# Routing coefficients of paired experts posted by one-hot matmuls to partition and tile, with look-ups masked four tiles at a time

## The diff under test

The partner's name is split into its partition (`place_p`) and its tile (`place_k`). `post` multiplies a one-hot matrix of partitions with a one-hot matrix of the 64 tiles that holds the coefficient, so that it lands in the host's own partition and tile, and the second look-up is gone. In the first look-up VectorE masks four tiles with one operation (`cut`) and ScalarE sums each (`sum_up`). In every unit, unit 0 included, a pick whose partner has a later name is now the guest. The work on unit n moves into the `hidden` passes of unit n+1, for n = 0, 1 and 2, and the places in `beside` move with it. Buffers change accordingly (`gates` is 128 x 64, `posts` lies on `claims`). The allocations and the list of semaphores are left out of the diff.

```diff
@@ -682,35 +682,31 @@
                         m = pe.transpose(tr[:, group % 2, P * q:P * q + P], hot_a[:, 4 * group + q, :], ident)
                     m.then_inc(first_turned, 1)
 
-            def look_up(unit, again=False):
-
-                if again:
-                    pe.wait_ge(gates_ready, unit + 1)
-                else:
-                    pe.wait_ge(table_ready, 1)
-                for group in range(4):
-                    n = n_look(unit, group, again)
+            def look_up(unit, lo=0, hi=4):
+
+                pe.wait_ge(table_ready, 1)
+                for group in range(lo, hi):
+                    n = 4 * unit + group
                     if n < 2:
                         pe.wait_ge(ln_set, 8)
                     else:
                         pe.wait_ge(look_read, n - 1)
-                    if not again:
-                        pe.wait_ge(first_t_ready, 4 * unit + group + 1)
+                    pe.wait_ge(first_t_ready, n + 1)
                     for q in range(4):
-                        m = pe.matmul(z[:, group % 2, P * q:P * q + P], hot_at[:, 4 * group + q, :],
-                                      (gates if again else table)[:, :], start=True, stop=True)
+                        m = pe.matmul(z[:, group % 2, P * q:P * q + P], hot_at[:, 4 * group + q, :], table[:, :],
+                                      start=True, stop=True)
                     m.then_inc(looked, 1)
 
-            def post_gates(unit):
-
-                pe.wait_ge(gates_weighed, unit + 1)
+            def post(unit):
+
+                pe.wait_ge(posts_ready, unit + 1)
                 if unit == 0:
                     pe.wait_ge(keys_read, UNITS - 1)
                 else:
                     pe.wait_ge(gates_ready, unit)
                 for k in range(TOPK):
-                    m = pe.matmul(yps[:, 0:NKEY], hot_a[:, k, :], claims[:, k, :], start=k == 0, stop=k == TOPK - 1)
-                m.then_inc(gated, 1)
+                    m = pe.matmul(yps[:, 0:UNITS * TOPK], hot_a[:, k, :], posts[:, k, :], start=k == 0, stop=k == TOPK - 1)
+                m.then_inc(posted, 1)
 
             for unit in range(1, UNITS):
                 unit_queries(unit)
@@ -729,14 +725,17 @@
                 claim_experts(unit)
             turn_first(0)
             look_up(0)
-            post_gates(0)
+            post(0)
+            turn_first(1)
+            look_up(1)
+            post(1)
             for b in range(2):
                 pe.matmul(sc[:, b, :], alpha_i[:, :], x1[:, b, :], start=True, stop=False)
             beside = {
-                (0, 3): lambda: (turn_first(1), look_up(1)), (0, 6): lambda: post_gates(1), (0, 8): lambda: look_up(1, True),
-                (0, 15): lambda: turn_first(2), (1, 0): lambda: look_up(2), (1, 2): lambda: post_gates(2),
-                (1, 4): lambda: look_up(2, True),
-                (1, 7): lambda: (turn_first(3), look_up(3)), (1, 9): lambda: post_gates(3), (1, 11): lambda: look_up(3, True),
+                (0, 2): lambda: turn_first(2), (0, 3): lambda: look_up(2, 0, 2),
+                (0, 6): lambda: look_up(2, 2, 3), (0, 7): lambda: look_up(2, 3, 4), (0, 12): lambda: post(2),
+                (0, 15): lambda: turn_first(3), (1, 0): lambda: look_up(3, 0, 2), (1, 1): lambda: look_up(3, 2, 3),
+                (1, 2): lambda: look_up(3, 3, 4), (1, 6): lambda: post(3),
             }
             for unit in range(UNITS):
                 for k in range(TOPK):
@@ -889,9 +888,19 @@
                 for group in range(4):
                     act.wait_ge(first_turned, 4 * unit + group + 1)
                     if unit:
-                        act.wait_ge(looked, n_look(unit - 1, group, unit > 1) + 1)
+                        act.wait_ge(looked, 4 * unit - 3 + group)
                     act.activation(hot_at[:, 4 * group:4 * group + 4, :].rearrange("p k s -> p (k s)"), tr[:, group % 2, :],
                                    ACT.Copy).then_inc(first_t_ready, 1)
+
+            def sum_up(unit):
+
+                for group in range(4):
+                    act.wait_ge(look_cut, 4 * unit + group + 1)
+                    for q in range(4):
+                        k, c = 4 * group + q, P * q
+                        m = act.activation(z[:, group % 2, c:c + P], z[:, group % 2, c:c + P], ACT.Copy,
+                                           accum_out=found[:, unit % 2, k:k + 1])
+                    m.then_inc(look_read, 1)
 
             def table_out():
 
@@ -914,13 +923,11 @@
             unit_exp(3)
             table_out()
             unit_gelu(0)
-            first_out(0)
-            unit_gelu(1)
-            unit_gelu(2)
-            first_out(1)
-            first_out(2)
-            unit_gelu(3)
-            first_out(3)
+            for unit in range(UNITS):
+                first_out(unit)
+                sum_up(unit)
+                if unit + 1 < UNITS:
+                    unit_gelu(unit + 1)
             act.activation(root_warm[:, :], con[:, 0:1], ACT.Sqrt)
             norm_root(2)
 
@@ -1220,79 +1227,70 @@
                 if unit == 0:
                     dve.wait_ge(claimed, UNITS)
                 else:
-                    dve.wait_ge(first_turned, 4 * unit)
-                    dve.wait_ge(gated, unit)
+                    dve.wait_ge(posted, unit)
                 one_hot(hot_a, unit, 0).then_inc(again_ready, 1)
                 link(one_hot(hot_b, unit, 1))
 
-            def read_out(unit, dst, again=False):
-
-                for group in range(4):
-                    n = n_look(unit, group, again)
-                    dve.wait_ge(looked, n + 1)
-                    for q in range(4):
-                        k, c = 4 * group + q, P * q
-                        m = dve.scalar_tensor_tensor(out=z[:, group % 2, c:c + P], in0=z[:, group % 2, c:c + P], scalar=1.0,
-                                                     in1=hot_b[:, k, :], op0=ALU.mult, op1=ALU.mult,
-                                                     accum_out=dst[:, k:k + 1])
-                    m.then_inc(look_read, 1)
-                dve.wait_ge(look_read, n_look(unit, 3, again) + 1)
+            def cut(unit, group):
+
+                dve.wait_ge(looked, 4 * unit + group + 1)
+                bank = z[:, group % 2, :].rearrange("p (q b) -> p q b", q=4)
+                dve.tensor_tensor(bank, bank, hot_b[:, 4 * group:4 * group + 4, :], ALU.mult).then_inc(look_cut, 1)
 
             def decide(unit):
 
-                read_out(unit, found)
-                link(dve.tensor_tensor(other[:, :], found[:, :], names(unit), ALU.subtract))
+                dve.wait_ge(look_read, 4 * unit + 4)
+                link(dve.tensor_tensor(other[:, :], found[:, unit % 2, :], names(unit), ALU.subtract))
                 dve.scalar_tensor_tensor(out=eid[:, :], in0=half_id[:, unit, 0, :], scalar=float(NKEY), in1=half_id[:, unit, 1, :],
                                          op0=ALU.mult, op1=ALU.add)
                 dve.tensor_copy(other_i[:, 0, :], other[:, :])
-                if unit == 0:
-                    dve.tensor_scalar(later[:, :], other[:, :], CLAIM + TOPK * P - 0.5, None, ALU.is_gt)
-                else:
-                    dve.tensor_tensor(later[:, :], other[:, :], names(unit), ALU.is_gt)
+                dve.tensor_tensor(later[:, :], other[:, :], names(unit), ALU.is_gt)
                 link(dve.tensor_scalar(few[:, :], other[:, :], CLAIM + PICKS - 0.5, None, ALU.is_lt))
                 dve.scalar_tensor_tensor(out=paired[:, :], in0=other[:, :], scalar=CLAIM - 0.5, in1=few[:, :],
                                          op0=ALU.is_gt, op1=ALU.mult)
-                dve.tensor_scalar(other_i[:, 1, :], other_i[:, 0, :], T - 1, None, ALU.bitwise_and)
                 link(dve.tensor_tensor(guest[:, :], later[:, :], few[:, :], ALU.mult))
-                dve.tensor_copy(token[:, :], other_i[:, 1, :])
-                dve.tensor_tensor(host[:, :], paired[:, :], guest[:, :], ALU.subtract)
                 dve.scalar_tensor_tensor(out=expert_v[:, unit, :], in0=guest[:, :], scalar=float(ABSENT), in1=eid[:, :],
                                          op0=ALU.mult, op1=ALU.add).then_inc(expert_v_ready, 1)
+                dve.tensor_tensor(host[:, :], paired[:, :], guest[:, :], ALU.subtract)
+                dve.tensor_scalar(other_i[:, 1, :], other_i[:, 0, :], T - 1, None, ALU.bitwise_and)
+                dve.tensor_scalar(other_i[:, 2, :], other_i[:, 0, :], P - 1, None, ALU.bitwise_and)
+                link(dve.tensor_scalar(other_i[:, 3, :], other_i[:, 0, :], 7, None, ALU.logical_shift_right))
+                dve.tensor_copy(token[:, :], other_i[:, 1, :])
+                dve.tensor_copy(place_p[:, :], other_i[:, 2, :])
+                link(dve.tensor_scalar(other_i[:, 4, :], other_i[:, 3, :], UNITS * TOPK - 1, None, ALU.bitwise_and))
+                link(dve.tensor_copy(place_k[:, :], other_i[:, 4, :]))
 
             def send(unit):
 
```

(105 more changed lines are left out.)

## The computation

```python
def _peer_chunk(xc, w_peer_q, sub_keys_1, sub_keys_2, expert_u, expert_v):
    ...
    v1, i1 = lax.top_k(s1, TOPK)
    v2, i2 = lax.top_k(s2, TOPK)
    cand = (v1[..., :, None] + v2[..., None, :]).reshape(C, PEER_HEADS, TOPK * TOPK)
    cidx = (i1[..., :, None] * N_KEYS + i2[..., None, :]).reshape(C, PEER_HEADS, TOPK * TOPK)
    best, pos = lax.top_k(cand, TOPK)
    eidx = jnp.take_along_axis(cidx, pos, axis=-1).reshape(C, PEER_HEADS * TOPK)
    g = jax.nn.softmax(best, axis=-1).reshape(C, PEER_HEADS * TOPK)
    u = expert_u[eidx]
    h = jnp.einsum('cd,ced->ce', xc, u, preferred_element_type=jnp.float32)
    a = (jax.nn.gelu(h, approximate=False) * g).astype(xc.dtype)
    return jnp.einsum('ce,ced->cd', a, expert_v[eidx])
```

## Baseline

| | before |
|---|---|
| time, median of 3 runs (range) | 737.99 us (737.45 to 738.87) |
| the profiled execution's own time | 738.98 us |
| its span on the slowest core (core 1) | 737.2 us |
| spans of the 8 cores | 729.1 to 737.2 us |
| busy PE / DVE / ACT / POOL | 499.1 / 372.7 / 65.2 / 200.6 us |
| bytes of the queue of gathers, q0 (software_dynamic) | 124.92 MB |
| bytes of the queue of weights, q1 | 116.09 MB |
| mean over the span | 328 GB/s |
| DMA engines busy, 40 slices of the span, in tenths | 8999999999999999999999999999999999869994 |
| VectorE busy, the same slices | 0500497411000100249789999999989757640002 |

### Its profile

The page is one execution under the profiler, slowest core; times in us unless marked ns, Lnnn a source line. Parts: engine busy times, 40 slices in busy tenths (PEclk is TensorE's granted clock), DMA queues, the critical chain, the costliest instruction groups (busy, mean ns, idle before and its releaser), DMA issues. The chain is left out here.

```text
span 737.2 us, 6679 instructions; the slowest of 8 cores (729.1 to 737.2 us)
## 1 busy us (share of the span) xinstructions
PE 499.1 (68%) x2604; PEld 221.4 (30%) x2604; DVE 372.7 (51%) x854; ACT 65.2 (9%) x139; POOL 200.6 (27%) x135
## 2 busy tenths in 40 slices
PE   3899998998666766597913035043668579799974
PEld 0122333333111212255602034030444255543211
DVE  0500497411000100249789999999989757640002
ACT  0000012542000010011010001000100000100000
POOL 0000000000000000005383455668855823135400
PEclk9899999999999999897856565566879889999998
DMA  8999999999999999999999999999999999869994
GB/s 241 339 343 337 346 337 338 343 341 340 337 344 343 339 345 339 342 339 342 341 329 342 343 338 337 321 332 339 345 335 341 325 342 343 294 210 325 347 340 156
DMA packets 35221, 241.43 MB, mean 328 GB/s; under 512 B 5186, under 2 KB 5442, under 8 KB 5990
## 3 DMA queue, kind: packets, MB, share of 16 engines
q0 software_dynamic: 18432, 124.92, 49.8%
q1 hardware_dynamic: 16758, 116.09, 46.4%
HBM read 249.78 MB, written 0.52 MB: 340 GB/s over the span
## 5 line engine op out<-in xcount | busy, mean ns | idle before, releaser
L381 POOL DMA_INDIRECT ring<-exp_u,expert x64 | 111.8, 1746 | 288.0 <-DVE expert L1186 209.9
L752 PE MATMUL sc<-ring,spread 128*64 128x512 f32 x512 | 124.0, 633 | 41.7 <-DMA ring<-exp_v,expert_v 41.7
L1305 DVE SCALAR_TENSOR_TENSOR ring<-ring,x 128x2048 f32<-128x2048 f32 x64 | 143.2, 2289 | 11.4 <-DMA ring<-exp_u,expert 11.2
L385 POOL DMA_INDIRECT ring<-exp_v,expert_v x64 | 87.3, 1365 | 83.3 <-PE sc L752 69.5
L415 PE MATMUL z<-ring,xT 128*64 128x512 f32 x384 | 90.6, 602 | 19.9 <-DMA ring<-weights 19.8
L752 PEld LDWEIGHTS sc<-ring,spread 128*64 128x64 f32 x512 | 35.9, 143 | 120.9 <-issue 61.4
L668 PE MATMUL sc<-claims,hot_a 128*128 128x128 f32 x128 | 21.7, 349 | 53.8 <-DVE claims L1203 53.8
L712 PE MATMUL yps<-claims,hot_a 128*128 128x128 f32 x128 | 24.2, 376 | 33.9 <-DVE claims L1203 33.9
L415 PEld LDWEIGHTS z<-ring,xT 128*64 128x64 f32 x384 | 24.4, 136 | 72.3 <-issue 36.9
L415 PE MATMUL z<-ring,mT 128*64 128x512 f32 x128 | 31.0, 604 | 16.2 <-DMA ring<-weights 15.4
L1109 DVE BATCH_NORM_STATS2 bank_stat<-sc 128x6 f32<-128x512 f32 x2 | 1.4, 700 | 72.7 <-PE sc L752 72.6
(11 more groups left out here) (247 smaller groups left out, 528.2 us busy)
## 6 DMA issues: line engine op xcount, KB each, us to landing
ring<-weights SPq DMA_DIRECT2D x108, 1024.0 KB, 33.6
xT<-x_t SPq DMA_DIRECT2D x1, 1152.0 KB, 11.7
ring<-exp_u,expert POOLq DMA_INDIRECT x64, 24.9
ring<-exp_v,expert_v POOLq DMA_INDIRECT x64, 24.7
out<-y SPq DMA_DIRECT2D x2, 256.0 KB, 2.1
xT<-x_t SPq DMA_DIRECT2D x1, 384.0 KB, 3.7
par<-params SPq DMA_DIRECT2D x1, 272.0 KB, 14.3
con<-consts SPq DMA_DIRECT2D x1, 172.0 KB
```

The source lines that it names most:

```text
L381: pool.indirect_dma_start(ring[n % RING][:, :], None, exp_u, bass.IndirectOffsetOnAxis(ap=expert[:, unit, k:k + 1], axis=0)).then_inc(gath ...
L385: pool.indirect_dma_start(ring[n % RING][:, :], None, exp_v, bass.IndirectOffsetOnAxis(ap=expert_v[:, unit, k:k + 1], axis=0), bounds_chec ...
L752: m = pe.matmul(sc[T * e:T * e + T, b, :], spread[:, unit, k, :], w[:, c:c + B], start=False, stop=last)
L1305: dve.scalar_tensor_tensor(out=row, in0=row, scalar=1.0, in1=x2[:].rearrange("p c f -> p (c f)"), op0=ALU.mult, op1=ALU.mult, accum_out=hi ...
```

## Forecast, written ahead of the run

The prediction took the kernel as bound by its gathers, with DMA engines full except in one late hole. It summed 738 - 9.4 - 1.8 + 3.5 = 730.3, stated as 731 us, between 726 and 738 us.

## On the chip

The edit cost 0.97% of the run time.

The changed kernel takes 745.51 us (median of 4 runs, 744.59 to 747.12) against 738.43 us for the kernel before: a ratio of 1.0097, 95% interval 1.0073 to 1.0122. It is 7 us slower. The profiled execution took 747.12 us, and its slowest core is core 3 with a span of 745.3 us.

The account below looks back on a forecast made before the run.

Parts of the forecast that it names:

- The late hole would close, -9.4 us: From 635 to 665 us gathers slow while TensorE holds v slots awaiting VectorE's unit 3 work; claimed closed, -9.4 us.
- Each unit's work becomes shorter, and nothing of unit 3 would hold the ring: Units 1 and 2 run a stage sooner with fewer VectorE passes; only unit 3 stays behind the u tiles, without long holds.
- Fewer rows in unit 0, -1.8 us: Pairs inside unit 0 now allowed; 0.62 MB less to gather, -1.8 us.
- A new, smaller hole of 3 to 4 us: Around 540 us, extra VectorE work among u tiles 1 and 2 nearly exhausts the gathers in flight; charged 3 to 4 us.
- the delay: VectorE's pair work grows from about 18 to 41 us, so it reaches unit 3's first u tile some 23 us later.
- the reserve: Transfers in flight when the gather issued at 520.3 us goes out: about 8 tiles or 22 us, used up almost exactly.
- a way to a slower kernel, of about 740 us: VectorE's cadence drains the ring early, look-ups still hold TensorE at unit 3; over 12 us lost; slower given 0.11.

## Review

### Why the forecast of a faster kernel was wrong

**The main cause.** The kernel is bound by its gathers, and the change made them wait at a new place. VectorE frees a ring slot when it has passed over a u tile. The change put 20 us of pair work per unit between the u tiles of unit 1 and of unit 2, where the kernel before had 18 us in both together; from the first pass over unit 1's u tiles to the first over unit 3's, 41 us beside the 32 passes instead of 18. The pass over the first u tile of unit 3 began at 538.4 us instead of 516.9 us. The median rate of the eight cores fell from 338 to 278 GB/s between 500 and 560 us (10.6 us lost) and from 335 to 307 GB/s between 440 and 500 us (4.9 us). GpSimd waited there three times for VectorE to let a slot go, 4.5, 7.7 and 6.3 us, and never for TensorE, and behind the two longer waits the DMA engines moved nothing for 1.5 to 3 us. Two runs show that it is VectorE's time and its place: about 20 us of idle passes put into the old kernel among the u tiles of unit 2 gave the same 278 GB/s and 750.5 us (ratio 1.0139), and the changed kernel with unit 1's work moved out of that stretch had 340 GB/s there and took 737.5 us (0.9949).

**The late hole would close, -9.4 us: right, and 1.7 us too large.** The rate from 635 to 665 us rose from 205 and 262 to 347 and 344 GB/s. As the median of all cores the gain is 7.7 us between 620 and 680 us; the forecast had taken the slowest core alone.

**Each unit's work becomes shorter, and nothing of unit 3 would hold the ring: half wrong.** The operations are fewer, but the chain up to the posting, on which TensorE waits with v slots in hand, is longer. With the new work at the old places the kernel took 747.0 us (1.0078), and TensorE waited 5.9 us ahead of the posting of unit 3 and 5.9 to 11.2 us, by core, ahead of that of unit 2, against 3.6 us each before. What closed the hole was that unit 2's work no longer stood behind the u tiles, not the new way of posting: it stayed closed (334.5 GB/s) with unit 1's work moved back among the u tiles of unit 3, and was open (265 GB/s) with all of the new work at the old places.

**Fewer rows in unit 0, -1.8 us: right in size.** Core 3 moved 0.72 MB less, 2.1 us at full rate.

**A new, smaller hole of 3 to 4 us: this is the term that failed; it measured 15.5 us.** The forecast had the delay itself right (23 us forecast, 21.5 measured; the eighth u gather of unit 3 was to be issued some 23 us late and came at 541.8 instead of 520.3 us), and it had the reserve right (22 us; the gathers issued there took 23.3 us to land). It then set one against the other down to zero. But a 1 MB gather that finds nothing ahead of it still takes 7.6 to 8.3 us from issue to landing, while the engines move 1 MB in 3.1 us. So at most 23 - 8 = 15 us of the reserve can be spent, and the rate fell before that: by 15 us the delay of 21.5 us would have cost 6.5 us, and 10.6 us were lost between 500 and 560 us. Passes that compute nothing, put into the old kernel among the u tiles of unit 2, show that the reserve has a threshold: about 9 us of them cost 1.2 us (ratio 1.0016, 0.9997 to 1.0036), about 20 us cost 10 us. With the 9 us the gathers landed after 12 to 17 us at 336 GB/s. An estimate from that, made afterwards, is a usable reserve of 23 - 12 = 11 us, which gives 10.5 us for the changed kernel and 9 us for the 20 us of passes; no run tested it.

It also looked at one moment. The reserve is smallest at the start of the u tiles of unit 2: there the kernel before needs only 14 to 17 us from issue to landing, and the changed kernel, with unit 0's work four tiles earlier and a lay-out added, needs about 9. That stretch was counted as full and cost 4.9 us. In two kernels with the new work of unit 0 at its old place the rate there was 321 and 330 GB/s against 307; the rest of that loss was not separated.

The forecast also named a way to a slower kernel, of about 740 us: VectorE at 3.5 us a tile against 3.1 us for DMA drains the ring, and the look-ups hold TensorE at unit 3 all the same. Its first half is what happened (the 32 tiles took 112 us, 3.5 us each). Its second half did not, and 740 us was still too little.

**Part of the issue time is VectorE's too.** Where VectorE runs pass after pass, an indirect DMA mostly keeps GpSimd for 1.9 to 2.7 us, and issues follow one another in the 2.2 us rhythm of the passes; with VectorE idle, late in the kernel, it takes 0.98 us. The Trainium skill, "SBUF — State Buffer", section "SBUF: two separate sides", says that GpSimd cannot write the descriptors of its DMAs while VectorE runs an operation in a two-port mode and so holds the port pair that they share. The trace agrees with the pattern, 2.2 us beside 0.98 us, but does not tell in which mode these passes run; no run here varied it by itself. This is not what made the new hole: the kernel before has the same 1.9 to 2.0 us from 500 to 530 us at 340 GB/s, and issues 2.2 to 2.8 us apart are still faster than the 3.1 us of a transfer. The waits for a slot made it. The Trainium skill, "DMA: Bandwidth & Descriptors", section "Anatomy of one DMA — SWDGE (gpsimd) path", fits about 2.0 us plus the bytes at 436 GB/s for one DMA, an estimate of 4.4 us for 1 MB. The shortest gather seen between 500 and 530 us took 7.6 us, so here the measurement decides.

### What to carry to other kernels

In a ring that feeds a DMA-bound kernel, treat the consumer's lag as a budget: the time to landing in the trace, less the shortest time to landing at which the rate still holds (12 us here; 8 us is that of an empty queue), is what work placed between the consumers may cost, and the budget is checked at its lowest point, not at its end. An engine that is off the critical path by busy share (VectorE had 51% of the span) is on it wherever it alone lets slots go. Closing a hole late in a pipeline (7.7 us here) is worth nothing if the work costs more in front of it (15.5 us), and a lead won early can be lost again if a later chain ends no sooner; so test a move of work by moving each part alone.

### What the runs showed of the hardware that was not expected

An indirect gather of 1 MB that finds the queue nearly empty lands 7.6 to 8.3 us after its issue begins, more than twice its 3.1 us at full rate. Where the time to landing was 14 to 17 us (the kernel before, 470 to 500 us) the rate was still 333 GB/s; where it was 7.6 to 9 us (the changed kernel, 500 to 530 us) it was 282 GB/s. With the queue empty, bytes flowed again only some 3 us after the next issue began (issue at 522.3 us, nothing moved until 525.5 us).

The 32 posting matmuls took 7.1 us at a granted TensorE clock of 0.50, 5.5 us at 0.68 and 3.8 us at 1.00. After the 5.9 us wait all of the posting ran at the lower of the two levels, 1.2 GHz, on all eight cores; after the 3.6 us wait of the kernel before part of it or none did.
